# Conditioning products in three places, projection tails under the next work, and query pairs loaded ahead of their group

## What was changed

It reorders the plan; no matmul, load or vector operation is added or dropped. Key and value tiles alternate, one step of the key projection ahead of each value tile, and the last steps of a projection stand between the items of what follows: the key tail between value tiles 8 and 9, the tail of the prompt keys between the first query tiles, the query tail between the first attention steps. Banks of the six early key tiles are marked as held until their first reader has been planned. The load of the first query pair and of the cache moves ahead of the second conditioning product behind the keys, which now has place 6. The query pair of group 1 is loaded ahead of the third such product (place 4), that of group 2 ahead of the weave of group 0, that of group 3 ahead of the weave of group 1. The six conditioning products in the first query projection take the places 7, 8 and 4 in turn (7 and 8 held the key pair), where all took place 4.

```diff
--- before.py
+++ after.py
@@ -218,6 +218,7 @@
         for t in range(KO):
             if c == 0:
                 kuse[t] = P.bank(t, 1, 1)
+                P.held.add(t)
             P.add("pmm", kpair, t, kuse[t], 2 * c, 2)
     for t in range(KO):
         for ld in kpair:
@@ -227,7 +228,7 @@
     P.ztr = {}
     P.kuse, P.quse = {}, [{} for _ in range(4)]
 
-    def proj_gen(pair, tiles, role, banks, pre=0, mods=(), step=4):
+    def proj_gen(pair, tiles, role, banks, pre=0, mods=(), step=4, mslots=(4,)):
         ready, rated, scaled = None, False, None
 
         def z_trans(i, t, u):
@@ -267,11 +268,13 @@
             i = nz[0]
             nz[0] += 1
             P.add("zfront", i, t, u, role)
+            if t < pre:
+                P.held.discard(u.b)
             if t % 2 == 1:
                 ready = (i - 1, t - 1)
             yield 0.216 * step
             if t in mods and len(modq):
-                mod_step(P.pool(banks), 4)
+                mod_step(P.pool(banks), mslots[mods.index(t) % len(mslots)])
                 yield 0.8
         yield 1.2
         P.add("zrstd", ready[0] // 2)
@@ -294,11 +297,8 @@
         for ld in vpair:
             P.read(ld, u)
 
-    kdone = False
     for t in range(8):
-        for _ in range(3):
-            if not kdone and next(kg, "done") == "done":
-                kdone = True
+        next(kg)
         v_tile(t)
         if t == 1:
             for tt in (8, 9):
@@ -316,27 +316,40 @@
                 x_trans(tt)
             for k in range(16):
                 P.add("modulate_p", k)
-    for _ in kg:
-        pass
-    mod_step(P.pool(ALLB), 4)
-    P.q0first = P.nload[2]
     q0pair = P.pair("w_in", win_idx(0), 2)
     P.add("cache", P.slot_reader[5])
+    next(kg)
+    next(kg)
+    mod_step(P.pool(ALLB), 6)
     kg2 = proj_gen(kpair, range(8, 12), "k", ALLB, step=16)
+    qpairs = [None, None, None, None]
     for t in range(8, 12):
+        v_tile(t)
+        if t == 8:
+            next(kg)
+        if t == 9:
+            next(kg, None)
+            next(kg, None)
         next(kg2, None)
-        v_tile(t)
-    for _ in kg2:
-        pass
+    qpairs[1] = P.pair("w_in", win_idx(512), 0)
     mod_step(P.pool(ALLB), 4)
     P.ckuse = {}
-    q0 = proj_gen(q0pair, range(NT), 0, ALLB, mods=(1, 3, 5, 7, 9, 11), step=16)
-    for n_, _ in enumerate(q0):
+    q0banks = list(ALLB)
+    q0 = proj_gen(q0pair, range(NT), 0, q0banks, mods=(1, 3, 5, 7, 9, 11), step=16, mslots=(7, 8, 4))
+    next(kg2)
+    next(q0)
+    next(kg2)
+    next(q0)
+    next(kg2)
+    next(q0)
+    next(kg2)
+    for n_ in range(3, 18):
+        next(q0)
         if n_ in (8, 10, 12, 14):
             c = (n_ - 8) // 2
             P.ckuse[c] = P.pool(ALLB)
             P.add("cktrans", c, P.ckuse[c])
-    qpairs = [None, P.pair("w_in", win_idx(512), 0), None, None]
+    q0banks[:] = [5, 6, 7]
 
     nun = [0]
     P.score_last = {}
@@ -461,16 +474,22 @@
 
     P.add("rtab")
     attn = attn_gen()
+    for _ in range(3):
+        for _ in range(2):
+            next(attn)
+        next(q0)
+    next(q0)
+    qpairs[2] = P.pair("w_in", win_idx(1024), 2)
     for g in range(4):
+        if g == 1:
+            qpairs[3] = P.pair("w_in", win_idx(1536), 0)
         if g < 3:
             fill = proj_gen(qpairs[g + 1], range(NT), g + 1, [5, 6, 7], mods=(0, 1, 3, 5, 6, 8, 10), step=4)
             ft = 12 * 3.46 + 6 * 0.45 + 7 * 0.8 + 3.2
-            n = 96 if g == 0 else 104
+            n = 90 if g == 0 else 104
             weave(itertools.islice(attn, n), n, fill, ft)
         else:
             weave(attn, 104 + 8, v01(), 2 * 20.9 + 1.6)
-        if g < 2:
-            qpairs[g + 2] = P.pair("w_in", win_idx(512 * (g + 2)), 2 - 2 * (g % 2))
     assert not modq
     P.nunits = nun[0]
     P.nzall = nz[0]
```

## What the kernel has to compute

```python
mod = (silu(c) @ w_mod + b_mod)                      # (1, 6 * 2048), one row for latents, one for prompts
sh_a, sc_a, g_a, sh_f, sc_f, g_f = split(mod, 6)
h = rms_norm(x, norm_a) * (1.0 + sc_a) + sh_a
z = h @ w_in                                         # attn q | attn k | attn v | ret q | ret k | ret v | ...
q_a = rms_norm(q_a.reshape(b, L, 16, 128), q_norm)   # then rotary, for latents
k_a = rms_norm(k_a.reshape(b, L, 4, 128), k_norm)
o_a = block_attention(q_use, k_all, v_all)           # keys: 512 cached, 1024 latent; prompts among themselves
# then retention, gates, output projections and a SwiGLU feed-forward
```

## Baseline

| | before |
|---|---|
| median of 3 runs | 3690.43 us (3687.02 to 3691.03) |
| the profiled execution: time, span of its slowest core | 3696.74 us, 3695.7 us |
| spans of the 8 cores | 3673.9 to 3695.7 us |
| TensorE busy, share of the span | 3368.8 us, 91% |
| VectorE, ScalarE busy | 1087.8 us (29%), 720.8 us (20%) |
| 160 to 260 us (keys and values): TensorE busy, granted clock | 79.50 us, 0.92 |
| 260 to 340 us (first query projection) | 61.04 us, 0.86 |
| 340 to 430 us (attention, group 0) | 74.52 us, 0.90 |
| 430 to 550 us (attention, group 1) | 104.16 us, 0.99 |

### Its profile

One profiled execution on the slowest core, in us unless ns is written; L12 is line 12 of the kernel. 1 busy time (PEld: TensorE's weight loads), 2 busy tenths in 40 slices (PEclk: granted clock), 3 DMA queues, 4 the chain that ended last, 5 costly groups with the idle time before them and its releaser, 6 DMA issues.

```text
span 3695.7 us, 51986 instructions; the slowest of 8 cores (3673.9 to 3695.7 us)
## 1 busy us (share of the span) xinstructions
PE 3368.8 (91%) x19697; PEld 1719.1 (47%) x19697; DVE 1087.8 (29%) x2685; ACT 720.8 (20%) x1454; POOL 221.8 (6%) x417
## 2 busy tenths in 40 slices
PE   2587888898999998979997998999999999999998
PEld 2243555664566554434443443444444444444443
DVE  1354444324666664112122113111012010210104
ACT  3232555552222220001111111100000000100001
POOL 0000000000000000000000000000000000000000
PEclk9898999999999999989998999999999999999999
DMA  9966445332332247989999997999889998899986
GB/s 201 166 120 114 94 77 99 74 75 44 66 69 61 49 82 155 187 160 189 193 177 203 177 177 158 195 171 168 146 151 211 171 168 150 152 216 170 169 146 132
DMA packets 99922, 525.29 MB, mean 142 GB/s; under 512 B 11808, under 2 KB 35296, under 8 KB 41056
## 3 DMA queue, kind: packets, MB, share of 16 engines
q0 software_dynamic: 61392, 422.60, 67.7%
q1 hardware_dynamic: 38288, 99.37, 8.2%
HBM read 902.53 MB, written 41.98 MB: 256 GB/s over the span
## 4 chain that ended last, share of the span: by engine, by line
PE 80%; DMA 13%; DVE 2%; issue 2%; ACT 2%; another core or an unknown queue 1%; DVEq 0%; POOL 0%; ACTq 0%; SPq 0%; POOLq 0%
PE pbk L1127 22%; PE pbk L990 16%; PE pbk L1149 11%; PE pbk L1084 9%; PE pbk L907 5%; PE pbk L982 5%; PE pbk L1106 5%; DMA sb_wsl<-w_mod 4%; DMA sb_wsl<-w_g 3%; PE pbk L965 2%; DMA sb_xsl<-x 2%; PE pbk L939 2%; DMA sb_wsl<-w_in 2%; DMA sb_wsl<-w_u 1%; PE pbk L1159 1%
## 5 line engine op out<-in xcount | busy, mean ns | idle before, releaser
L1127 PE MATMUL pbk<-sb_hT,sb_wsl 128*128 128x512 bf16 x4224 | 921.6, 381 | 24.0 <-DMA sb_wsl<-w_g 20.6
L990 PE MATMUL pbk<-sb_hT,sb_wsl 128*128 128x512 bf16 x3072 | 686.9, 382 | 10.0 <-ACT sb_kzb L1176 3.4
L1127 PEld LDWEIGHTS pbk<-sb_hT,sb_wsl 128*128 128x128 bf16 x4224 | 414.5, 98 | 528.9 <-issue 37.8
L990 PEld LDWEIGHTS pbk<-sb_hT,sb_wsl 128*128 128x128 bf16 x3072 | 300.7, 98 | 359.5 <-issue 21.2
L1149 PE MATMUL pbk<-sb_wsl,sb_hid 128*128 128x512 bf16 x1936 | 418.3, 379 | 0.0
L1402 DVE TENSOR_TENSOR sb_hid<-pbk,sb_su 128x512 bf16<-128x512 f32 x132 | 91.1, 691 | 804.4 <-PE pbk L1127 804.4
L907 PE MATMUL pbk<-sb_wsl,sb_hT 128*128 128x512 bf16 x1152 | 298.9, 403 | 27.1 <-DMA sb_wsl<-w_in 11.1
L1149 PEld LDWEIGHTS pbk<-sb_wsl,sb_hid 128*128 128x128 bf16 x1936 | 189.4, 98 | 228.4
L1176 ACT ACTIVATE sb_pT<-pbk 128x512 bf16<-128x512 f32 x416 | 225.1, 603 | 121.8 <-PE pbk L939 111.2
L1176 ACT ACTIVATE sb_su<-pbk 128x512 bf16<-128x512 f32 x132 | 78.8, 597 | 803.9 <-PE pbk L1127 803.9
L1402 DVE TENSOR_TENSOR sb_tB<-pbk,sb_bcg 128x512 f32<-128x512 f32 x96 | 66.1, 689 | 486.5 <-PE pbk L1149 362.2
(11 more groups left out here) (149 smaller groups left out, 2312.8 us busy)
## 6 DMA issues: line engine op xcount, KB each, us to landing
sb_wsl<-w_in POOLq DMA_DIRECT2D x84, 1024.0 KB, 15.6
sb_wsl<-w_g POOLq DMA_DIRECT2D x66, 1024.0 KB, 22.5
sb_wsl<-w_u POOLq DMA_DIRECT2D x66, 1024.0 KB, 21.8
sb_wsl<-w_d POOLq DMA_DIRECT2D x60, 1024.0 KB, 9.2
sb_wsl<-w_mod POOLq DMA_DIRECT2D x48, 1024.0 KB, 10.8
sb_wsl<-w_ba POOLq DMA_DIRECT2D x24, 1024.0 KB, 18.0
sb_wsl<-w_br POOLq DMA_DIRECT2D x24, 1024.0 KB, 17.0
sb_wsl<-w_out POOLq DMA_DIRECT2D x24, 1024.0 KB, 14.2
```

The source lines that it names most:

```text
L990: ins = mm(pbk[u.b][:], lhsT=wv(ld, 16, 256)[:, k, c0:c0 + 128], rhs=hT[:, k, b * 512:(b + 1) * 512], start=k == 0, stop=k == 15)
L1127: ins = mm(pbk[u.b][:], lhsT=wv(ld, 16, 256)[:, k, e * 128:(e + 1) * 128], rhs=hT[:, k, b * 512:(b + 1) * 512], start=k == 0, stop=k == 15)
```

## Timing with the edit

Run time went up by 1.1%.

| | before | after |
|---|---|---|
| executions compared | 3687.0 to 3691.3 us | 3729.9 and 3731.3 us |
| ratio, 95% interval | | 1.0112 (1.0094 to 1.013) |
| middle core of such an execution | 3683.3 us (profiled) | 3718.0 and 3721.4 us |
| profiled execution, cores 0 to 3 | 3678.6, 3674.8, 3695.7, 3688.9 us | 3728.5, 3701.7, 3719.6, 3705.5 us |

The change makes the kernel 1.12% slower, about 41 us; the prediction on record was +9 us, to 3699 us, with 3717 us as the upper end.

What follows compares the result with a forecast made beforehand. Between 160 and 360 us TensorE was taken as bound by waits its fixed order imposes, for weights in transfer and uncovered norm chains; +47 - 34 = +13 us, shaded to +9, gave 3699 us, between 3680 and 3717.

Steps and rivals of the forecast that it cites:

- Direction and mechanism: 160 to 360 us: conditioning products wait for loads queued behind large loads, outweighing the waits removed; slower by over 0.2%, chance 0.52.
- The added waits: Conditioning products behind the keys (14 and 18 us) and first products of group 1's and 2's projections (6, 9): about 47 us.
- The removed waits for conditioning loads: First query projection: three places let each conditioning load issue two products earlier, so six waits of 13.9 us go.
- The transposes: Waits in front of the transposes: 11 of 14.3 us go, about 3 us stay for vector work one value tile does not cover.
- The clock: Query projection, clock at 0.86: fewer gaps should give back about 4 us.
- The shading: Whole sum: +13 us lowered to +9, since stalled TensorE work lets the other engines catch up.
- waits for weight pairs: Group 1's pair: its waits of 3.13 and 1.50 us go.

## Afterwards

### Why the prediction was wrong: right direction and cause, wrong sum

**Main cause.** The change makes GpSimd issue pairs of weight tiles (2 MB) ahead of single conditioning loads (1 MB) that TensorE needs first. GpSimd issues in plan order, and a pair waits until its place is free, so the conditioning load behind it is issued just as late and lands behind 2 MB (or 2 MB and the cache), 21 to 26 us after its issue. TensorE, also in order, stood 13.3, 21.9, 11.7 and 8.5 us at four conditioning products, 55.3 us together. With the loads moved alone the kernel before became 1.51% slower (3728.6 to 3732.2 us); with only the loads put back the changed kernel took 3671.0 and 3673.3 us, 0.9992 of the kernel before; with the same early pairs but each of the four conditioning loads issued ahead of its pair the ratio was 1.0017.

The Trainium skill, page "DMA: Bandwidth & Descriptors", section "Queues, rings and completion order", states for the queues of SyncE and ScalarE that each DMA engine consumes the descriptors of a ring in ring order. The traces agree in effect for the queue of GpSimd. Before the change, on core 2:

```profile
318.77 0.53 POOL L1833 DMA_DIRECT2D sb_wsl<-w_mod  x1 [9.78 <-PE pbk L898]
319.29 1.07 POOL L1833 DMA_DIRECT2D sb_wsl<-w_in  x2
...
349.32 0.53 POOL L1833 DMA_DIRECT2D sb_wsl<-w_mod  x1 [18.26 <-PE pbk L898]
...
358.06 0.99 PE L898 MATMUL pbk<-sb_sct,sb_wsl 128*128 128x2 bf16 x32 [4.29 <-DMA sb_wsl<-w_mod]
```

The conditioning load issued at 349.32 us, when the pair ahead of it was already in use, was used at 358.06 us, 8.7 us later, against 21 to 26 us behind a pair.

Point by point, for the kernel as changed:

- *Direction and mechanism.* Slower, by conditioning loads behind pairs: right.
- *The added waits* were forecast at 14 + 18 + 6 + 9 = 47 us. Measured 13.3, 21.9, 11.7 and 8.5 us. The second was undersized by 4 us: the load landed 24.2 us after its issue, about as forecast, but TensorE was there 2.3 us after the issue. The third was undersized by 6 us: the load landed 21.0 us after its issue, and TensorE was there after 21.0 - 11.7 = 9.3 us; at the fourth it was there after 12.7 us. The size came from a pair's second tile, used 23.6 us after its issue and counted as having one load ahead of it. That count was wrong: it had two, the first tile of its pair and the conditioning load of 318.77 us above. A conditioning load behind a pair has two ahead of it as well, and so the figure fitted by luck.
- *The removed waits for conditioning loads* (13.9 us, by three places instead of one): the term held. In the changed kernel the query projection has no such wait left, nor has group 1's pair. With the three places alone the ratio was 0.996 (0.9943 to 0.9977), 15 us faster; there 8.1 us of it came back as longer waits of the transposes for VectorE.
- *The transposes.* This step failed: 11 us were to go by setting the tails under the next work. On core 2 these waits fell by 6.5 us, from 17.8 to 11.3 us, and came back as waits for banks not yet emptied, for which nothing had been booked: in front of projection and conditioning matmuls 9.4 us behind VectorE's `sb_t` (3.8 before), in front of token transposes 4.5 us (1.5 before). With the order of tiles, tails and banks alone the ratio was 1.0008 (0.9997 to 1.0019). The error was to see only the gap in front of the transposes. VectorE was already 33.7 us busy in the 50 us from 160 us on, which fits a chain that could be moved but not hidden; no run tested that reading by itself.
- *The clock.* This step failed too: 4 us were to come back for fewer gaps. The gaps became fewer and much longer, and the granted clock of 160 to 260 and of 260 to 340 us fell from 0.92 and 0.86 to 0.85 and 0.81. What that cost is small: for the same 4532 matmuls TensorE was busy 502.5 us before and 504.5 us after on core 2 (5.7 and 4.6 us more on cores 0 and 1, 4.6 us less on core 3). After the 21.9 us wait the next 32 projection matmuls took 9.49 us, but before the change 32 of them behind a wait of 2.9 us took 9.58 us; with no long wait ahead the same 32 take 7.07 us. The Trainium skill, page "TensorE: Matmul & The Clock Gate", section "What's actually happening", gives the two levels as 1.2 and 2.4 GHz with the array idle and busy; the traces agree, in that the slow matmuls come right behind the idle time.
- *The shading.* The sum was +13 us, and I took 4 us off because idle time would let the other engines catch up. No row supported that.

The single parts add up to the whole: +1.51% (loads), -0.40% (three places), +0.08% (order of tiles and tails) are +1.19%, and 1.12% (0.94 to 1.3) was measured.

The sum can also be checked in microseconds on core 2, over the stretch from the conditioning product ahead of the keys to the first three loads behind the query projections. First the kernel before, then the changed one (length, busy us and instructions of TensorE first):

```profile
156.32:755.27 598.95, 502.46 (x4532) 303.38 (x4530) 274.98 (x602) 268.20 (x540) 26.00 (x48) 0.95 0.51 95
154.95:787.77 632.82, 504.47 (x4532) 303.88 (x4530) 272.92 (x602) 267.39 (x540) 25.94 (x47) 0.92 0.47 90
```

| TensorE, core 2, us | forecast | measured |
|---|---|---|
| waits at the four conditioning products behind pairs | +47 | +55.3 |
| all other waits for `w_mod` | -13.9 | -21.6 |
| waits for weight pairs | -4.6 | -4.9 |
| transposes waiting for VectorE's chain | -11 | -6.5 |
| waits for banks (`sb_t`, token transposes) | 0 | +8.6 |
| other waits | 0 | +0.9 |
| busy time of the same matmuls | -4 | +2.0 |
| sum | +13.5 | +33.8 |

The stretch grew by 47.3, 38.8, 33.8 and 30.8 us on cores 0 to 3, 37.7 us in the mean. So the forecast fell short by 8 us of added waits, 13 us at the transposes and banks together, 6 us of clock and busy time and the 4 us of shading; the other conditioning waits, 8 us better than booked, hid a part of that.

### What to carry to other kernels

When one in-order engine issues all loads, put each load by when it is needed: a prefetch that must first wait for its place delays everything behind it, so the load for the next product belongs ahead of it. Where it has to stand behind a pair, its product should be planned 21 to 26 us later here, the time such a load took. Prefetching earlier is only free if nothing needed sooner stands behind it in the queue. And before booking a gain from covering a chain, look at how busy the engine of that chain is in the stretch; here it was two thirds busy, and the wait moved to its banks.

### What the runs showed that I had not expected

With three places alone the six conditioning products stopped waiting for the most part, and the waits of transposes for VectorE in the same projection grew from 14.3 to 22.4 us: the slow loads had been hiding the norm chain. One of the four loads had its place free long before: with it issued ahead of the first query pair it left at 152.9 us, 60 us earlier than in the change, and its product did not wait at all. What held it back in the change was only its position behind a pair that could not go out yet.
